# A bidirectional encoder layer on eight cores: Strassen's scheme for the mixer's gate products, a new load order, and sums queued before weight loads

### Which function is being tuned?

```python
def reference(x, mem, ...):          # x (8, 2048, 2048) float32, D_MODEL 2048
    h = rms_norm(x, g_mix)
    z = h @ w_in                     # widths: q 1024, k 256, v 256, conv u/B/C 3 x 1024, gates 2 x 2048
    q, k, v, cu, cb, cc, gl = split(z)
    q, k = apply_rope(q), apply_rope(k)
    y_attn = windowed_gqa_sink(q, k, v, sink) @ w_attn_out       # |i-j| <= 128, 8 q heads, 2 kv heads
    y_conv = (cb * short_conv_centred(cc * cu, conv_w)) @ w_conv_out
    g_a, g_c = split(sigmoid(gl + b_gate))                       # (S, 2048) each
    x = x + (g_a * y_attn + g_c * y_conv) @ w_o
    x = x + memory_cross_attention(rms_norm(x, g_cross), rms_norm(mem, g_mem), w_cq, w_ckv, w_co)
    hf = rms_norm(x, g_ffn)
    x = x + (silu(hf @ w_gate) * (hf @ w_up)) @ w_down           # D_FF 5632
    return rms_norm(x, g_final)
```

### What was edited?

Six parts.

1. In `mix`, `hT` is multiplied in place by the scale of its tokens (`normalise`), the first half during the last conv block, whose three pieces are therefore taken half by half. Gate blocks 0 and 1 are still computed with plain products.
2. Gate blocks 2 to 15 are taken in pairs, as 2 x 2 block products (output block x half of the input features, against half of the features x half of the tokens), in the form of Strassen's scheme with seven products of 8 matmuls instead of eight. DVE makes the sums of weights for each pair (four operations of 128 x 1024 in bf16) and, once in a pass, the sums of activations; seven additions build the four outputs, five of them on DVE and two on POOL.
3. The first pass loads x and the weights in another order, without the waits that held the second half of x and the halo; the q products of heads 0 and 1 take both halves at once, behind k and v; the sums of squares are added up on DVE instead of partly on POOL.
4. The part of x that `mix` had loaded for the output projection is loaded by `out_proj`.
5. Before the FFN, the pending additions of the sums of squares are queued at the end of `cross`, ahead of the weight loads that GpSimd issues between the first FFN products; every second one of some casts there goes to DVE.
6. In the FFN the gate's scale, SiLU and product of both halves are queued before the up products of both.

Heads 5 to 7 also lose a variant of the rotary code, and the sums of squares of the memory tokens are added up earlier, on DVE.

```diff
+    gates = view(r_lo + 49152, F32, (8, HW))
+    mixT = [view(c_lo, BF16, (8, HW)), view(r_lo + 16384, BF16, (8, HW)), view(r_lo + 24576, BF16, (8, HW))]
+    wsum = [[view(lo, BF16, (8, 128)) for lo in los] for los in (
+        (kv_lo + 2304, kv_lo + 8192, kv_lo + 8192 + 4608), (sq_lo, sq_lo + 2048, acc_lo))]
...
+    def normalise(hf, lo, hi):
+        for k in range(lo, hi):
+            tt(hT[:, hf, k, :], hT[:, hf, k, :], rstd[:, hf, :], ALU.mult)
+
+    def token_sums(Ts, lo, hi):
+        t1, t2, t4 = Ts
+        for k in range(lo, hi):
+            tt(t1[:, k, :], hT[:, 1, k, :], hT[:, 0, k, :], ALU.subtract)
+            tt(t2[:, k, :], hT[:, 1, 8 + k, :], t1[:, k, :], ALU.subtract)
+            tt(t4[:, k, :], hT[:, 0, 8 + k, :], t2[:, k, :], ALU.subtract)
+
+    def token_sums_last(lo, hi):
+        for k in range(lo, hi):
+            tt(hT[:, 1, k, :], hT[:, 1, 8 + k, :], hT[:, 1, k, :], ALU.subtract)
+
+    pairn = [0]
+
+    def pair_load(key0, key1):
+        w0 = wF(key0); w1 = wF(key1)
+        s1, s2, s4 = wsum[pairn[0] % 2]
+        pairn[0] += 1
+        return w0, w1, s1, s2, s4
+
+    def pair_sums(pw):
+        w0, w1, s1, s2, s4 = pw
+        tt(s1, w1[:, 0:8, :], w1[:, 8:16, :], ALU.add)
+        tt(w1[:, 0:8, :], w0[:, 0:8, :], w1[:, 0:8, :], ALU.subtract)
+        tt(s2, s1, w0[:, 0:8, :], ALU.subtract)
+        tt(s4, w0[:, 8:16, :], s2, ALU.subtract)
+
+    def pair_products(pw, Ts, tmp, outs, done, between):
+        w0, w1, s1, s2, s4 = pw
+        t1, t2, t4 = Ts
+        c1, p5, u = tmp
+
+        def part(w, rhs):
+            b = balloc()
+            for k in range(8):
+                mm(bank(b), w[:, k, :], rhs[:, k, :], k == 0, k == 7)
+            return b
+
+        b = part(w0[:, 0:8, :], hT[:, 0, 0:8, :])
+        act(c1, bank(b), AF.Copy)
+        bfree(b)
+        b = part(s1, t1)
+        act(p5, bank(b), AF.Copy)
+        bfree(b)
+        b = part(s2, t2)
+        tt(u, bank(b), c1, ALU.add)
+        bfree(b)
+        b = part(w1[:, 0:8, :], hT[:, 1, 0:8, :])
+        tt(outs[2], bank(b), u, ALU.add)
+        bfree(b)
+        tt(outs[1], u, p5, ALU.add, "pool")
+        tt(outs[3], outs[2], p5, ALU.add, "pool")
+        b = part(w0[:, 8:16, :], hT[:, 0, 8:16, :])
+        wfree()
+        tt(outs[0], bank(b), c1, ALU.add)
+        bfree(b)
+        between()
+        done(3, outs[3])
+        done(0, outs[0])
+        b = part(s4, hT[:, 1, 8:16, :])
+        tt(outs[1], bank(b), outs[1], ALU.add)
+        bfree(b)
+        done(1, outs[1])
+        b = part(w1[:, 8:16, :], t4)
+        wfree()
+        tt(outs[2], bank(b), outs[2], ALU.add)
+        bfree(b)
+        done(2, outs[2])
...
             dma_x(xT[:, 0, c, :], c, 0, HW)
             if c == 1:
                 wissue(); wissue()
+                for i in range(4):
+                    dma("pool", ident4[:, i * 128:(i + 1) * 128], cst_d[:, 0:128], sb_writes=[ident4[:, i * 128:(i + 1) * 128]])
         dma("sp", onesF, cst_d[:, 128:256], sb_writes=[onesF])
         wissue(xT[:, 0, 9, :]); wissue(xT[:, 0, 13, :])
+        load_cs(0, xT[:, 0, 13, :])
         for c in range(16):
-            dma_x(xT[:, 1, c, :], c, HW, HW, wb[:, 2, 0:1] if c == 0 else None)
-            if c == 7:
-                load_cs(0)
-        wissue(xT[:, 1, 8, :]); wissue(xT[:, 1, 12, :])
+            dma_x(xT[:, 1, c, :], c, HW, HW)
         for c in range(16):
-            dma_x(xhalo[:, c, :], c, T, 128, wb[:, 4, 0:1] if c == 0 else None)
+            dma_x(xhalo[:, c, :], c, T, 128)
+        wissue(xT[:, 1, 13, :]); wissue(xT[:, 1, 15, :])
         dma("sp", mask, cst_d[:, 256:640], sb_writes=[mask])
 
         ring = Squares(SQ6)
-        st0 = Stat({"dve": acc[:, 0, :], "pool": accS[:, 0, :]}, ring)
-        st1 = Stat({"dve": acc[:, 1, :], "pool": accS[:, 1, :]}, ring)
+        st0 = Stat({"dve": acc[:, 0, :]}, ring)
+        st1 = Stat({"dve": acc[:, 1, :]}, ring)
         for c in range(16):
             cast(hT[:, 0, c, :], xT[:, 0, c, :], 0, c, "act" if c % 2 else "dve")
             st0.add(xT[:, 0, c, :], "dve")
         ring.flush()
-        for i in range(4):
-            dma("pool", ident4[:, i * 128:(i + 1) * 128], cst_d[:, 0:128], sb_writes=[ident4[:, i * 128:(i + 1) * 128]])
         wk = [wF(("in", 8)), wF(("in", 9))]
-        bk = [balloc(), balloc()]
-        for k in range(16):
+
+        def k_both(hf):
+            bk = [balloc(), balloc()]
+            for k in range(16):
+                for g in range(2):
+                    mm(bank(bk[g]), wk[g][:, k, :], hT[:, hf, k, :], k == 0, k == 15)
+            return bk
+
+        def half_scales(hf, st):
+            finish(st.accs(), rstd[:, hf, :])
+            rope_tables(hf * HW, HW, rstd[:, hf, :])
+            columns(rstd[:, hf, :], 4, rcol[:, 4 * hf:4 * hf + 4], sqS[:, 3, :])
+
+        def k_ropes(bk, hf):
             for g in range(2):
-                mm(bank(bk[g]), wk[g][:, k, :], hT[:, 0, k, :], k == 0, k == 15)
+                rope(bank(bk[g]), HW, hf * HW, kT[:, g, hf * HW:(hf + 1) * HW])
+                bfree(bk[g])
+
+        bk = k_both(0)
+        half_scales(0, st0)
         wv = [wload(("v", q)).rearrange("p (k c) -> p k c", c=256) for q in range(2)]
         vb = v_blocks(wv, 0, [tok(0, e) for e in range(4)], list(range(4)))
-        finish(st0.accs(), rstd[:, 0, :])
-        rope_tables(0, HW, rstd[:, 0, :])
-        columns(rstd[:, 0, :], 4, rcol[:, 0:4], sqS[:, 3, :])
-        for g in range(2):
-            rope(bank(bk[g]), HW, 0, kT[:, g, 0:HW])
-            bfree(bk[g])
+        k_ropes(bk, 0)
         v_out(vb)
-        wq = [wF(("in", h)) for h in range(2)]
-        for c in range(8):
+        for c in range(16):
             cast(hT[:, 1, c, :], xT[:, 1, c, :], 0, c, "dve" if c % 4 == 3 else "act")
-            st1.add(xT[:, 1, c, :], "dve" if c % 3 == 1 else "pool")
-        for h in range(2):
-            b = proj(wq[h], hk(0))
-            q_rope(b, h, 0)
-        for c in range(8, 16):
-            cast(hT[:, 1, c, :], xT[:, 1, c, :], 0, c, "dve" if c % 4 == 3 else "act")
-            st1.add(xT[:, 1, c, :], "dve" if c % 3 == 1 else "pool")
+            st1.add(xT[:, 1, c, :], "dve")
+        ring.flush()
+        bk = k_both(1)
+        vb = v_blocks(wv, 4, [tok(1, e) for e in range(4)], list(range(4, 8)))
+        half_scales(1, st1)
...
+        k_ropes(bk, 1)
+        v_out(vb)
+        for n in (1024, 512, 256):
+            tt(xf[:, 0:n], xf[:, 0:n], xf[:, n:2 * n], ALU.add)
+        tt(accH, xf[:, 0:128], xf[:, 128:256], ALU.add)
+        b = proj2(wF(("in", 0)), hk)
+        wfree()
         finish([accH], rstdH, 128)
-        rope_tables(HW, HW, rstd[:, 1, :])
-        columns(rstd[:, 1, :], 4, rcol[:, 4:8], sqS[:, 3, :])
-        v_out(vb)
-        for g in range(2):
-            rope(bank(b1[g]), HW, HW, kT[:, g, HW:T])
-            bfree(b1[g])
-        for h in range(2):
-            q_rope(bq[h], h, 1)
         rope_tables(T, 128, rstdH)
         columns(rstdH, 1, rcol[:, 8:9], sqS[:, 3, :])
         act(Vt[:, 8, :], bank(bh)[:, 256:512], AF.Copy, scale=rcol[:, 8:9])
@@ -636,6 +700,12 @@
             rope(bank(bh)[:, g * 128:(g + 1) * 128], 128, T, kT[:, g, T:T + 128])
         bfree(bh)
         tt(rH2, rstdH[:, 0:1], rstdH[:, 0:1], ALU.mult)
+        for hf in range(2):
+            q_rope(b[hf], 0, hf)
+        b = proj2(wF(("in", 1)), hk)
+        wfree()
+        for hf in range(2):
+            q_rope(b[hf], 1, hf)
...
+            split = j == 7
+            if split:
+                ws = [wF(("in", m + j)) for m in (12, 28, 20)]
+                bs = [[proj(w, hk(0))] for w in ws]
+                bu, bc, bb = bs
+                cu_out(it, j, bu, 0)
+                cc_out(it, j, bc, 0)
+                normalise(0, 0, 4)
+                bu.append(proj(ws[0], hk(1)))
+                bh = halo(ws[0]) if it == 0 else None
+                wfree()
+                cu_out(it, j, bu, 1)
+                cu_halo(bh, sl)
+                normalise(0, 4, 10)
+                slot(s0 + 3 * j)
+                bc.append(proj(ws[1], hk(1)))
+                bh = halo(ws[1]) if it == 0 else None
+                wfree()
+                cc_out(it, j, bc, 1)
+                cc_halo(it, j, bh, sl)
+                normalise(0, 10, 16)
+                ca = conv_taps(j, sl)
+                slot(s0 + 3 * j + 1)
+                bb.append(proj(ws[2], hk(1)))
+                wfree()
...
     def mix(it):
-        for c in range(8, 16):
-            x_in(it, 0, c)
-        for c in range(16):
-            b = proj2(wF(("in", 36 + c)), hk)
-            wfree()
-            for hf in range(2):
-                tt(ga[:, hf, :], bank(b[hf]), rstd[:, hf, :], ALU.mult)
-                bfree(b[hf])
-                act(ga[:, hf, :], ga[:, hf, :], AF.Sigmoid, bias=bgate[:, c:c + 1])
-            b = proj2(wF(("in", 52 + c)), hk)
-            wfree()
-            for hf in range(2):
```

(160 more changed lines are left out.)

68 lines of the change are left out of this document (14 added, 54 removed).

### What does the profiler show before the change?

The page is one execution under the profiler, slowest core; times in us unless marked ns, Lnnn a source line. Parts: engine busy times, 40 slices in busy tenths (PEclk is TensorE's granted clock), DMA queues, the critical chain, the costliest instruction groups (busy, mean ns, idle before and its releaser), DMA issues.

```text
span 3603.7 us, 47048 instructions; the slowest of 8 cores (3598.8 to 3603.7 us)
## 1 busy us (share of the span) xinstructions
PE 3479.2 (97%) x17046; PEld 1628.6 (45%) x17046; DVE 1218.6 (34%) x2006; ACT 800.0 (22%) x1564; POOL 818.2 (23%) x941
## 2 busy tenths in 40 slices
PE   5899999999899999999999999999989999999998
PEld 2345444444344444444454444444434444444445
DVE  4555333326211111211577643332442121121124
ACT  4255211135300000000233631112461000000014
POOL 2421100012422022112454110001232202211223
PEclk8899999999999999999999999999999999999999
DMA  7444544473444444444666344447434444445443
GB/s 182 71 71 76 107 77 76 76 158 53 66 77 76 77 77 77 73 80 77 132 147 133 60 87 76 76 77 146 66 52 76 75 77 77 77 77 97 77 75 109
DMA packets 107793, 315.20 MB, mean 87 GB/s; under 512 B 12464, under 2 KB 21040, under 8 KB 107568
## 3 DMA queue, kind: packets, MB, share of 16 engines
q0 software_dynamic: 72000, 256.02, 43.1%
q1 hardware_dynamic: 35568, 56.19, 5.4%
HBM read 551.36 MB, written 16.78 MB: 158 GB/s over the span
## 4 chain that ended last, share of the span: by engine, by line
PE 92%; ACT 2%; DVE 2%; issue 1%; DMA 1%; POOL 1%; SPq 1%; DVEq 0%; ACTq 0%; POOLq 0%
PE ps L328 91%; ACT arena L343 2%; DVE arena L346 1%; POOL arena L346 1%; DMA arena<-xT 1%; PE ps L331 1%; SPq L369 1%; DMA arena<-wp 0%; DVE arena L357 0%; DVE arena L350 0%; ACT L343 0%; DVE arena L354 0%; DVEq L144 0%; ACTq L144 0%; POOL arena L369 0%
## 5 line engine op out<-in xcount | busy, mean ns | idle before, releaser
L328 PE MATMUL ps<-arena 128*128 128x512 bf16 (+3 forms) x16550 | 3457.2, 371 | 109.7 <-DVE arena L346 35.9
L328 PEld LDWEIGHTS ps<-arena 128*128 128x128 bf16 x16550 | 1599.5, 98 | 1949.7 <-issue 182.0
L346 DVE TENSOR_TENSOR arena<-ps,arena 128x512 f32<-128x512 f32 (+6 forms) x1324 | 829.1, 656 | 2163.3 <-PE ps L328 1204.6
L343 ACT ACTIVATE arena<-arena 128x512 f32<-128x512 f32 (+7 forms) x1140 | 661.6, 623 | 2561.0 <-DVE arena L346 2332.7
L369 POOL DMA_DIRECT2D arena<-wp x496 | 272.0, 549 | 2270.0 <-PE ps L328 2068.4
L346 POOL TENSOR_TENSOR arena<-arena 128x512 f32<-128x512 f32 (+3 forms) x437 | 545.1, 1257 | 508.5 <-ACT arena L343 365.4
L346 DVE TENSOR_TENSOR arena<-arena 128x512 f32<-128x512 f32 (+3 forms) x295 | 172.5, 588 | 140.2 <-POOL arena L346 49.1
L343 ACT ACTIVATE arena<-ps 128x1024 bf16<-128x1024 bf16 (+3 forms) x114 | 82.9, 768 | 42.1 <-PE ps L328 35.6
L343 ACT ACTIVATE arena<-ps,arena 128x256 f32<-128x256 f32 (+4 forms) x107 | 50.5, 491 | 156.1 <-PE ps L328 101.4
L350 DVE TENSOR_SCALAR arena<-arena 128x4 f32<-128x4 f32 (+3 forms) x157 | 64.2, 446 | 28.1 <-DMA arena<-xT 21.7
L354 DVE SCALAR_TENSOR_TENSOR arena<-arena 128x1024 f32<-128x1024 f32 (+1 forms) x48 | 61.5, 1295 | 24.0 <-ACT arena L343 22.1
(11 more groups left out here) (8 smaller groups left out, 6.1 us busy)
## 6 DMA issues: line engine op xcount, KB each, us to landing
arena<-wp POOLq DMA_DIRECT2D x400, 512.0 KB, 5.4
arena<-xT SPq DMA_DIRECT2D x128, 256.0 KB, 11.4
arena<-wp POOLq DMA_DIRECT2D x64, 480.0 KB, 5.0
arena<-wp POOLq DMA_DIRECT2D x32, 448.0 KB, 9.0
outT<-arena SPq DMA_DIRECT2D x48, 256.0 KB, 3.6
outT<-arena SPq DMA_DIRECT2D x32, 128.0 KB, 2.4
arena<-cs SPq DMA_DIRECT2D x4, 576.0 KB, 7.5
arena<-memT SPq DMA_DIRECT2D x16, 128.0 KB, 3.5
```

The lines of the kernel that those rows point to most:

```text
L328: pr.add("pe", lambda e: e.matmul(out, lhsT, rhs, start=start, stop=stop), reads=[lhsT, rhs], writes=[out])
L343: pr.add("act", lambda e: e.activation(out, in_, func, **kw), reads=rd, writes=wr)
L346: pr.add(eng, lambda e: e.tensor_tensor(out, in0, in1, op), reads=[in0, in1], writes=[out])
```

### How fast was the old version?

| what | value |
|---|---|
| time, median of three runs | 3610.93 us (3606.9 to 3991.22) |
| the profiled execution | 3604.82 us, span 3603.7 us |
| TensorE (PE) busy | 3479.2 us, 97% |
| VectorE (DVE) busy | 1218.6 us, 34% |
| ScalarE (ACT) busy | 800.0 us, 22% |
| GpSimd (POOL) busy | 818.2 us, 23% |
| granted TensorE clock, mean of a core | 0.987 to 0.989 |
| matmuls | 17046 |
| chain that ended last | PE 92%, ACT 2%, DVE 2%, DMA 1%, POOL 1% |

### Did it help?

Change in run time: -2.4%.

The changed kernel took 3525.36 us in the median of its four runs against 3610.77 us, and the ratio is 0.976 with a 95% interval of 0.9727 to 0.9792. The profiled execution took 3517.57 us, its span 3516.5 us, 87.2 us less than the 3603.7 us of before. The forecast was 77 us less, 3534 us, with a range of 3508 to 3568 us.

What follows compares the result with a forecast made beforehand. TensorE was taken to bound the kernel where the change acts most, in the mixer. Matmuls 48, start 25 and FFN entry 10, less 6 us of stalls, made 77 us off 3611: 3534 us, range 3508 to 3568 us.

Steps and rivals of the forecast that it cites:

- The matmuls: Mixer's gate pairs, both passes: 28 pairs each drop 8 matmuls, so 224 go at 0.214 us, 48 us gained.
- VectorE's sums stay hidden: Mixer's steady loop: some 115 us more VectorE work in a pass, weight sums queued one or two products ahead.
- The rival by which the kernel would have become slower: Gate pairs: weight sums hold up evictions, 3 to 4 us for 28 pairs; about 3630 us, no chance of its own given.
- The start: First pass's start: second half of x sooner, sums off POOL, 14 us of q products moved behind; 25 us gained.
- The first step: Start: without the gate on its loads, the second half of x should land some 12 us sooner.
- the forecast's second step: Start: the sums of squares no longer trail on POOL; no separate size given within the 25 us.
- Ahead of the FFN: FFN entry: two POOL additions and a merge, 4.2 us, vanish if queued earlier; 5 us a pass, 10 us gained.
- From conv to gates: Mixer's change from conv to gates: some 40 us VectorE work against 41 us products; 3 us stall a pass, 6 us lost.

### Why was the prediction right, and where not?

I forecast 77 us off; 87.2 us went by the spans, 85.4 us by the medians of the four runs. The main cause is the scheme with seven products: it leaves out 224 matmuls of 0.214 us. With plain products in its place the kernel's span was 3562.7 us, 46.2 us more than the 3516.5 us of the changed kernel (43.8 us more by the medians, 3563.83 against 3520.06 us), and in the mixer of the second pass 112 matmuls and 23.84 us came back. The second cause is the start of the kernel, 24 to 26 us; the third the order of sums and weight loads ahead of the FFN, 15 us.

- *The matmuls, 48 us predicted.* Right, because in the mixer TensorE was busy for 50 of 50 us and was not waiting for anything: only less work could shorten it. That VectorE's sums stay hidden was right with more room than I gave: a sum of 128 x 1024 bf16 took 0.695 us and not 1.3 us. VectorE's work rose to 28.3 us in 50, and TensorE's rate stayed at 233 matmuls. The rival by which the kernel would have become slower, evictions held up by these sums in every pair, did not appear: plain products without them ran at the same rate.

- *The start, 25 us predicted, 26.6 us measured; the right amount by luck, since half of the reason was wrong.* The forecast had two steps: the second half of x would land some 12 us sooner without a wait on its loads, and the sums of squares would no longer trail on GpSimd. The first step failed: with those waits alone put back into the changed kernel, its span was 3515.8 us, no longer than without them. I had overlooked four loads of 32 KB each: the identity, a constant with which VectorE brings the scales into columns, queued on GpSimd behind two weight loads that wait for x. VectorE waited 12.86 us for it, ScalarE 16.96 us for VectorE, and all casts of the second half stood behind that in ScalarE's queue. With these four loads put back alone the new start lost 18.5 us of its gain. But the gain can't be added up from parts: the early identity alone moved the old kernel by 2.6 us, since TensorE then waited 15.32 us for a q piece instead; with the last sums of squares queued ahead of the weight loads as well, by 8.2 us more. That bears out the forecast's second step: a wait of 6.11 us for the scales went. The rest, some 15 us of the 26, should lie in the new order of the products, which needs no q piece before the k and v products of both halves, and in what was changed with it (the sums all on VectorE, the rotary variant). None of these was run alone, so this share is argued, not shown. TensorE's longest wait there, 13.56 us in the kernel before, was ended by a weight piece; beside it stood the wait for the identity, which the row doesn't name, and I took the landing of x for the culprit. In the old order x may have counted in another way: the load of the piece that TensorE waited for had itself stood until 49.34 us, 23.41 us, for a tile of the second half of x. The waits on the loads were put back only in the new order; the kernel before without them was not run, so that rival is open.

- *Ahead of the FFN, 10 us predicted, 14.5 us measured.* The mechanism was right: additions on GpSimd stood behind a weight load that waits for TensorE. The term was too small. I had counted the two additions and the merge, 4.2 us, and little behind them. Without the early queueing of these additions alone the span grew by 14.5 us, 7.8 us in the first pass and 6.7 us in the second, at the FFN's entry: a standstill of 5.67 us and, behind it, slower matmuls of the scales (2.04 us for a pair against 1.10 us) and the later chain. The new order of gate and up work, undone alone, cost 1.7 us, no more than the spread of the cores.

- *From conv to gates, 6 us of loss predicted, 8.0 us measured, for another reason.* I had charged VectorE's backlog of 40 us of work, in both passes. The first pass gained its full 24 us (24.2 us between a late group of attention transposes and cross-attention's scores). In the second the first gate product took the PSUM bank that the last conv product's output still occupied, because banks are dealt in turn and it was this one's. With the deal moved on by one bank, the same work on VectorE and no other edit, the standstill of 5.25 us and the slow clock after it (0.78 from 2072 to 2087 us) went, and that pass became 8.0 us shorter. VectorE's backlog did make the reading of that bank late (2081.40 us), but it costs nothing where TensorE doesn't need the bank. The Trainium skill's page "PSUM — Partial Sum Buffer", section "PSUM bank collisions raise a hardware error", asks for semaphores that guard PSUM by bank and quadrant, or more simply by bank, and not by address. Here a product of 128 x 512 float32 takes a whole bank, so the runs can't tell such a guard from one by address; they show only that with another bank the wait is gone.

- *What I had not counted.* Cross-attention gained some 2 us in the first pass and 3 us in the second, the rest of the first FFN 1 us, and q, k, v to conv of the second pass lost 2 us. None of these was isolated. With them the terms make 48 + 26.6 + 14.5 + 5 + 1 - 8 - 2, about 85 of the 87.2 us.

### What carries over to other kernels?

Where one engine is busy without a gap, count its instructions: here the change in their number times their pitch gave 48 us, and 44 to 46 us were measured. Where it stands still, the releaser that a row names is the last of several, and taking that one away may only uncover the next; follow the queue of each engine in the chain back to the first instruction that waited, and look above all for small loads and short additions queued behind a DMA issue that waits for something else. After reordering work at the border of two stages, check which PSUM bank the first product of the new stage is given, and whether its last reader has run by then.

### What did the runs show of the hardware beyond that?

A wait of TensorE cost more than its length: behind 5.25 us of standstill 24 matmuls took 7.92 us instead of 5.1 us. The granted clock was 0.50 from 2082.2 to 2087.5 us, the lower of the two levels, 1.2 GHz, and 1.00 from 2087.5 to 2090 us, so the gap cost 8.0 us in all. VectorE added two bf16 operands of 128 x 1024 in 0.695 us, against 0.693 us for a sum of two float32 operands of 128 x 512, so twice the elements in the same time; a scaling of 128 x 512 with one bf16 and one float32 operand took 0.686 us. In the changed kernel the DMA engines were busy for 95% of the first 50 us, and x came early enough with the old waits on its loads or without them; what cost time there was a small load that others stood behind.
